# Latent attention's four chains in phase by twos, with the rotary products of an even and an odd head adjacent

**Trace summary.** How to read it: one execution, slowest core, us unless ns; L and a number is a source line. 1 busy time by engine, 2 the same in 40 slices (tenths; PEclk the granted TensorE clock), 3 DMA queues, 4 the chain that set the end, 5 groups by cost and what they waited for, 6 DMA issues and landing times.

```text
span 3366.6 us, 42512 instructions
## 1 busy us (share of the span) xinstructions
PE 3253.5 (97%) x17130; PEld 2750.7 (82%) x17130; DVE 2185.5 (65%) x2995; ACT 1485.8 (44%) x1936; POOL 199.8 (6%) x279
## 2 busy tenths in 40 slices
PE   7999999999999999999999999999897999999998
PEld 5888887888888888888888877876666988888786
DVE  6787778776666666666666656555556776676444
ACT  6434544454434434443444455433444444444343
POOL 1100001000010000000000100000021000000000
PEclk9999999999999999999999999999998999999999
DMA  7887667977677777777766756543444566656764
GB/s 254 268 256 233 187 196 238 311 234 249 205 243 221 230 221 218 222 228 222 219 221 214 235 176 202 171 135 87 119 150 137 165 186 187 188 185 189 233 194 158
DMA packets 470405, 688.96 MB, mean 205 GB/s; under 512 B 26272, under 2 KB 311968, under 8 KB 468928
## 3 DMA queue, kind: packets, MB, share of 16 engines
q1 hardware_dynamic: 435584, 551.89, 52.3%
q0 software_dynamic: 34624, 134.35, 12.7%
HBM read 673.55 MB, written 12.60 MB: 204 GB/s over the span
## 4 chain that ended last, share of the span: by engine, by line
PE 89%; DVE 5%; ACT 3%; DMA 2%; issue 1%; POOL 0%; SPq 0%; ACTq 0%; DVEq 0%; POOLq 0%
PE lin L586 24%; PE lin L603 15%; PE lin L605 14%; PE lin L604 14%; PE lin L587 12%; DVE wlo L1568 2%; ACT whi L982 1%; PE psS L710 1%; PE psS L732 1%; PE lin L594 1%; PE psS L551 1%; PE lin L595 1%; PE lin L596 1%; PE psM L625 0%; PE psT L721 0%
## 5 line engine op out<-in xcount | busy, mean ns | idle before, releaser
L1568 DVE TENSOR_TENSOR wlo<-raw,whi 128x1024 fp32r<-128x1024 f32 (+2 forms) x1056 | 1281.9, 1215 | 1070.6 <-ACT whi L982 1066.6
L982 ACT ACTIVATE whi<-raw 128x1024 fp32r<-128x1024 f32 (+2 forms) x1056 | 1106.8, 1049 | 1416.5 <-PE lin L605 792.8
L586 PE MATMUL lin<-h_both,whi 128*128 128x512 f32 x1280 | 452.3, 399 | 0.0
L587 PE MATMUL lin<-h_both,wlo 128*128 128x256 f32 x1280 | 359.5, 281 | 0.0
L586 PE MATMUL lin<-hb_both,whi 128*128 128x512 f32 x896 | 322.5, 403 | 0.0
L586 PEld LDWEIGHTS lin<-h_both,whi 128*128 128x128 f32 x1280 | 240.5, 188 | 59.9
L586 PE MATMUL lin<-hk_both,whi 128*128 128x512 f32 x768 | 276.7, 403 | 0.0
L1659 DVE SCALAR_TENSOR_TENSOR acc_x<-raw_ada,csil,acc_x 128x512 f32<-128x512 f32 x360 | 268.4, 746 | 0.0
L603 PE MATMUL lin<-whi,ha_both 128*128 128x512 f32 x640 | 257.9, 403 | 4.6 <-DVE ha_both L1598 4.4
L587 PE MATMUL lin<-hb_both,wlo 128*128 128x256 f32 x896 | 250.8, 280 | 0.0
L605 PE MATMUL lin<-whi,ha_both 128*128 128x512 f32 x640 | 250.6, 392 | 0.0
(11 more groups left out here) (532 smaller groups left out, 5798.8 us busy)
## 6 DMA issues: line engine op xcount, KB each, us to landing
raw_ada<-in_w_ada POOLq DMA_DIRECT2D x192, 512.0 KB, 5.3
raw<-in_w_up SPq DMA_DIRECT2D x176, 512.0 KB, 3.5
raw<-in_w_in_b SPq DMA_DIRECT2D x160, 512.0 KB, 4.5
raw<-in_w_in_a SPq DMA_DIRECT2D x128, 512.0 KB, 3.9
raw<-in_w_kv SPq DMA_DIRECT2D x128, 512.0 KB, 4.4
raw<-in_w_in SPq DMA_DIRECT2D x88, 512.0 KB, 3.7
raw<-in_w_down SPq DMA_DIRECT2D x88, 512.0 KB, 4.5
raw<-in_w_mem_kv SPq DMA_DIRECT2D x64, 512.0 KB, 4.8
```

Of the source, the lines that this page charges most:

```text
L586: nc.tensor.matmul(banks[c].rearrange("p (a s) -> p a s", a=2), wh, both[:, :, k, :], start=first, stop=False)
L587: ins = nc.tensor.matmul(banks[c][:, 0:S], wl, xhi[:, k, :], start=False, stop=last)
L982: return nc.scalar.activation(out, in_, ACT.Copy)
L1568: nc.vector.tensor_tensor(wlo[:, j, 0:n], raw[:, u % RAW_SLOTS, 0:n], whi[:, j, 0:n].bitcast(F32), ALU.subtract).then_inc(*split.mark(u))
```

**Starting point.**

- median of 3 runs: 3368.13 us (3364.12 to 3368.7)
- the profiled execution's own time: 3367.88 us
- its span: 3366.6 us
- TensorE (PE) busy: 3253.5 us, 97%
- VectorE (DVE) busy: 2185.5 us, 65%
- ScalarE (ACT) busy: 1485.8 us, 44%
- share of PE in the chain that ended last: 89%
- granted TensorE clock, mean: 0.986 of full speed

**Reference program.**

```python
q_mla = concatenate([q_nope, axial_rope(q_rope)], -1)   # per head 128 + 64 wide
k_mla = concatenate([k_nope, broadcast(k_rope, heads)], -1)   # the 64 rotary columns are shared by the heads
s = einsum('bhqd,bhkd->bhqk', q_mla, k_mla) * 192 ** -0.5
o_mla = einsum('bhqk,bhkd->bhqd', softmax(s), v_mla)
```

**Change tried.** The order of the chains inside a slot becomes 0, 3, 1, 2, and their starting slots become 0, 2, 2, 0 for chains 0 to 3 on all three engines. The odd heads (chains 2 and 3) issue the rotary product ahead of the nope product; the even heads keep nope first. So where two chains compute scores in one slot, the issue order on TensorE is nope (even), rotary (even, rows 0 to 63), rotary (odd, rows 64 to 127), nope (odd).

```diff
+        MLA_ORDER, MLA_PHASE = (0, 3, 1, 2), (0, 2, 2, 0)
...
         def pe_latent(i):
...
-            yield from pauses(i % 3)
+            yield from pauses(MLA_PHASE[i])
...
-                nc.tensor.matmul(bank, qnT[:, h, q], knT[:, h, :], start=True, stop=False)
-                nc.tensor.matmul(bank, qrT[half, h // 2, q], krT[half, :], start=False, stop=True).then_inc(*mla_p.mark((h, tt, "scores")))
+                across = [(qnT[:, h, q], knT[:, h, :]), (qrT[half, h // 2, q], krT[half, :])]
+                if i >= 2:
+                    across.reverse()
+                for n, (queries, keys) in enumerate(across):
+                    ins = nc.tensor.matmul(bank, queries, keys, start=(n == 0), stop=(n == 1))
+                ins.then_inc(*mla_p.mark((h, tt, "scores")))
...
-                yield from abreast(pe, [pe_latent(i) for i in range(4)], 4)
+                yield from abreast(pe, [pe_latent(i) for i in MLA_ORDER], 4)
```

More of the change, by code:

```diff
@@ L1523, in attention @@
                 yield PAUSE
-                yield from abreast(act, [act_latent(i) for i in range(4)], 4)
+                yield from abreast(act, [act_latent(i) for i in MLA_ORDER], 4)
                 yield from act_mix_l()
@@ L2329, in attention @@
                 yield PAUSE
-                yield from abreast(dve, [dve_latent(i) for i in range(4)], 4)
+                yield from abreast(dve, [dve_latent(i) for i in MLA_ORDER], 4)
                 yield from dve_mix_l()
```

**Effect.** About level: a run takes 0.35% less time than it did.

| | before | after |
|---|---|---|
| median | 3367.06 us (3364.12 to 3368.7, 5 runs) | 3354.02 us (3352.91 to 3356.04, 5 runs) |
| ratio, 95% interval | | 0.9965 (0.9955 to 0.9976) |
| profiled execution's own time | 3367.88 us | 3353.2 us |
| its span | 3366.6 us | 3351.9 us |
| PE busy | 3253.5 us, 97% | 3238.3 us, 97% |

The kernel is faster by 13.0 us in this comparison, 8 to 15 us by the interval. Of the engines only TensorE does less; the other two do the same work.

The account below looks back on a forecast made before the run. The prediction took TensorE alone to bound the stretch where the change acts. From 3368.1 us it took 8.4 us for eight pairs and added 0.5 us for waits: 3360.2 us, given as 3360.5 us, range 3356 to 3367 us.

Parts of the forecast that it names:

- TensorE alone bounds the stretch: Latent attention, where the change acts: TensorE busy 119.61 of 120 us, so time leaving its queue leaves the kernel's end.
- The two run at once: Paired rotary products in latent attention: different row halves and banks let both overlap, each pair for the price of one.
- eight pairs give back 8 x 1.05 = 8.4 us: Rotary products of the latent attention: eight pairs, each costing one product of 1.05 us, save 8.4 us.
- 0.5 us for waits that do appear: Latent attention: allowance of 0.5 us for waits from two chains' maxima and exponentials bunching in one slot.
- the feared way to a slower kernel: Waits of some 0.8 us in all 16 transpose slots, 12.8 us, giving 3372.5 us; slower by over 0.2%: 0.07.
- The base: Whole kernel before the change: the starting time of 3368.1 us from which the forecast subtracted its gain.

**Why the prediction was too cautious.**

The prediction was 3360.5 us with a range of 3356 to 3367 us; measured were 3354.02 us, below the range, and 3357.24 us, inside it, when the changed kernel was run again ten times. Direction and mechanism were right. The gain of the pairs was sized too small, and how far the first comparison fell below the forecast was in part luck.

The main cause of the gain: in each of eight pairs the rotary product of an even head (rows 0 to 63) and that of an odd head (rows 64 to 127) run at once on TensorE, which is the full engine there. Together they take 1.06 us of its queue. "Stretch" is here the time from the first score of the latent attention to the first transpose of its result; it lasted 108.3 us before and 98.7 us after, 9.6 us less. With all else as in the change but both rotary products in the same rows, they took 0.96 + 0.95 us, and the stretch lasted 105.5 us: 6.8 us are the overlap of the two halves. A further 3.2 us come from fewer passages, that is changes between products over 128 and over 64 rows: with nope and rotary products alternating in the same slots the stretch lasted 108.7 us. The new order and phases by themselves cost 0.4 us, and no run took these apart. Sum: 6.8 + 3.2 - 0.4 = 9.6 us.

Point by point:

- "TensorE alone bounds the stretch" held. TensorE was busy 109.62 of 110 us there after the change, and the whole 9.6 us of the stretch arrive at the end of the kernel: the two profiled executions are 14.75 us apart where the stretch ends and 14.7 us at the last matmul.
- "The two run at once" held: at most 0.01 us between their starts in all eight pairs. The forecast had taken this from two products over 64 rows in the differential attention, whose first records last 0.69 us "like the record of one product alone"; the rows it named hold no such record of a lone product, but the two records of a lone rotary product do last 0.69 and 0.59 us. The Trainium skill ("TensorE: Matmul & The Clock Gate", "Why this matters for your kernels") has matmuls in distinct row groups run concurrently, their starts at most 4 ns apart. This trace agrees as far as its 0.01 us resolve it, with starts 0.00 to 0.01 us apart.
- The term "eight pairs give back 8 x 1.05 = 8.4 us" was mis-sized; this is the step that failed. In its place the eight pairs took 9.6 us out of the stretch. The term read the price of a rotary product off its own row alone, and the product behind it paid too: the product with the values took 0.99 us behind a rotary product (2277.93 to 2278.92 us) and 0.89 us behind a product over 128 rows (2264.75 to 2265.64 us). And once the pair stands together, it has two passages in place of four. Counted over the rows of a pair, before is 2 x (0.95 + 1.05 + 0.10) = 4.20 us and after 0.95 + 1.06 + 0.96 = 2.97 us, so 1.23 us per pair and 9.8 us for eight. The figures before stood in the trace of the kernel before. The Trainium skill ("TensorEngine Tiling (Array Packing)", "Key Properties") says that a change of tiling mode, unlike one of tile, drains TensorE. The runs are in keeping with it: a change of the row count costs about 0.2 us, a change of half at one row count none that the rows show.
- "0.5 us for waits that do appear" was not needed. PE has no wait in the stretch after the change. The maxima (VectorE) and exponentials (ScalarE) of two chains in one slot held up no transpose, and the feared way to a slower kernel, a wait in all 16 slots of transposes for 12.8 us, did not open: with the new order and phases alone the stretch grew by 0.4 us.
- The base was 3368.1 us, the median of three runs; that of five was 3367.1 us and that of 29 on the second occasion 3366.5 us.
- The rest of the distance is scatter. The forecast is 6.5 us above the result: 1.2 us from the pairs, 0.5 us from the waits, 0.3 us because 3360.5 was given where the sum was 3360.2, about 1.1 us from the base, and 3.4 us because the comparison gave 13.0 us where the stretch gives 9.6 us; repeated, it gave 9.2 us. Single executions of the kernel before run from 3362.5 to 3370.6 us, and the first profiled execution of the changed kernel was 5.2 us early before it reached any changed code. The range reached only 4.5 us below the forecast, less than this scatter and the mis-sized terms (1.7 us) can make together.

The scatter goes with the granted clock. With the new order and phases alone the median was 1.8 us below before while the stretch was 0.4 us longer; those executions ran at a mean clock of 0.9879 against 0.9867, and at 0.987 alone their mean is 3366.4 us against 3366.0 us before. With the change it is 3355.5 us there, from four executions. In the stretch itself the clock was full in every profiled execution, so the stretches compare without it.

Left open: why the clock granted differs between executions of one kernel, what the 0.4 us of the new order and phases are, and whether the late weight load is what makes a passage dear.

**What to carry to other kernels.**

Where products over 64 rows stand alone on a full TensorE, place two of them in different row halves directly behind each other, as here into different banks (one bank for both was not tried): here both took 1.06 us where one took 1.05 us. Count the gain over the whole run of products, neighbours included, since each passage between row counts costs on both of its sides, and order the rest so that the passages are few. To size a small local change, measure between two landmarks inside the trace, where the clock is full: here the stretch repeated to 0.1 us, while whole executions of one kernel scatter by 8 us. Where whole times are compared, compare executions of one granted clock.

**What the runs showed of the hardware.**

A passage between a product over 128 rows and one over 64 rows costs about 0.2 us at full clock, 0.10 us on the product ahead and 0.10 us on the one behind. In the weight-load rows it shows as a load that starts at the same instant as its own matmul, with 0.76 us of idle time before it; between float32 products of one row count the load starts 0.43 us ahead, under the running product, even where both use the same rows 0 to 63 (2275.39 for 2275.82 us).

Two products over 64 rows in different halves start at most 0.01 us apart in all eight pairs. The semaphore increment behind the first of the two did not part them, nor did a wait, already met, that stands between them in six of the eight pairs. Two products that each have their own increment overlap as well, in the differential attention: both start at 2380.00 us.

Whole times follow the granted clock: 3367.7 us on average at 0.986 and 3366.0 us at 0.987 in the kernel before.
